# First and last SwiGLU: one 512-column product for the high and low token parts

**Trace summary.** One profiled execution on the slowest core, in us unless ns is written; L12 is line 12 of the kernel. 1 busy time (PEld: TensorE's weight loads), 2 busy tenths in 40 slices (PEclk: granted clock), 3 DMA queues, 4 the chain that ended last, 5 costly groups with the idle time before them and its releaser, 6 DMA issues. The chain is left out here.

```text
span 2243.9 us, 33497 instructions
## 1 busy us (share of the span) xinstructions
PE 2195.9 (98%) x13158; PEld 1893.8 (84%) x13158; DVE 1392.7 (62%) x2125; ACT 937.4 (42%) x1552; POOL 685.3 (31%) x321
## 2 busy tenths in 40 slices
PE   8999999999999999989999999999999999989999
PEld 8988899998888877757788888788888878879998
DVE  4655454478878577675776675687655484347335
ACT  5664455542222255354522223342222254465443
POOL 3433345422222233221122222412222243213444
PEclk9999999999999999999999999999999999999999
DMA  8446545554554322111244533334544262214553
GB/s 304 153 187 244 188 161 196 174 198 175 191 225 163 107 96 78 66 39 38 104 161 147 189 142 120 106 140 170 196 174 162 88 156 88 76 39 167 169 194 110
DMA packets 79579, 329.94 MB, mean 147 GB/s; under 512 B 19088, under 2 KB 29456, under 8 KB 55872
## 3 DMA queue, kind: packets, MB, share of 16 engines
q1 hardware_dynamic: 79424, 327.81, 41.2%
HBM read 326.70 MB, written 1.08 MB: 146 GB/s over the span
## 5 line engine op out<-in xcount | busy, mean ns | idle before, releaser
L2280 POOL TENSOR_TENSOR WL<-WF,WH 128x1024 fp32r<-128x1024 f32 (+1 forms) x244 | 580.8, 2381 | 1347.8 <-ACT WH L1098 1347.4
L554 PE MATMUL ps<-Hh,WH 128*128 128x256 f32 (+1 forms) x2288 | 593.1, 338 | 3.5 <-ACT Hh L1227 1.5
L558 PE MATMUL ps<-Hh,WL 128*128 128x256 f32 (+1 forms) x2288 | 589.5, 337 | 2.6 <-DVE WL L1624 2.1
L562 PE MATMUL ps<-Hl,WH 128*128 128x256 f32 (+1 forms) x2288 | 588.9, 336 | 0.8 <-DVE Hl L1634 0.8
L1098 ACT CAST WH<-WF 128x1024 fp32r<-128x1024 f32 (+2 forms) x501 | 460.9, 957 | 283.7 <-PE ps L562 265.0
L554 PEld LDWEIGHTS ps<-Hh,WH 128*128 128x128 f32 x2288 | 393.8, 190 | 54.9 <-issue 8.0
L558 PEld LDWEIGHTS ps<-Hh,WL 128*128 128x128 f32 x2288 | 394.8, 190 | 49.3 <-DVE WL L1624 3.8
L562 PEld LDWEIGHTS ps<-Hl,WH 128*128 128x128 f32 x2288 | 395.0, 190 | 46.1 <-DVE Hl L1634 1.0
L1702 DVE CUSTOM_DVE_ANT_0 TMP<-AR 128x1024 f32<-128x1024 f32 x216 | 394.9, 1868 | 17.8 <-DMA AR<-in_ada 16.9
L1624 DVE TENSOR_TENSOR WL<-WF,WH 128x1024 fp32r<-128x1024 f32 (+2 forms) x263 | 313.8, 1194 | 101.7 <-ACT WH L1098 101.1
L558 PE MATMUL ps<-HIDh,WL 128*128 128x512 f32 (+1 forms) x880 | 305.4, 347 | 1.6 <-DVE WL L1624 1.6
(11 more groups left out here) (264 smaller groups left out, 2241.2 us busy)
## 6 DMA issues: line engine op xcount, KB each, us to landing
WF<-in_w SPq DMA_DIRECT2D x170, 1024.0 KB, 4.8
AR<-in_ada SPq DMA_DIRECT2D x120, 512.0 KB, 5.7
WF<-in_w SPq DMA_DIRECT2D x80, 704.0 KB, 4.1
AR<-in_piece SPq DMA_DIRECT2D x12, 1024.0 KB, 7.7
AR<-bias_rows SPq DMA_DIRECT2D x12, 256.0 KB, 7.1
AR<-in_rpb SPq DMA_DIRECT2D x12, 256.0 KB, 6.4
AR<-in_cond SPq DMA_DIRECT2D x2, 1024.0 KB, 7.4
X<-in_x SPq DMA_DIRECT2D x2, 512.0 KB, 4.1
```

What stands on the lines that cost most here:

```text
L554: e.matmul(b, h[:, k, col], hi[:, 0:T], start=x == 0, stop=False)
L558: e.matmul(b, l[:, k, col], hi[:, 0:T], start=False, stop=False)
L562: m = e.matmul(b, h[:, k, col], lo[:, 0:T], start=False, stop=x == n - 1)
L2280: e.tensor_tensor(l[:, k0:k1, :], src[:, k0:k1, :], h[:, k0:k1, :].bitcast(F32), ALU.subtract).then_inc(*up("p_lo", ("lo", i, q)))
```

**Timings so far.**

- time before, median of 3 runs: 2248.92 us (2247.44 to 2249.53)
- the profiled execution: 2245.71 us, span 2243.9 us
- granted TensorE clock, mean: 0.998
- TensorE matmul (PE) busy: 2195.9 us (98%)
- TensorE weight load (PEld) busy: 1893.8 us (84%)
- VectorE (DVE) busy: 1392.7 us (62%)
- ScalarE (ACT) busy: 937.4 us (42%)
- GpSimd (POOL) busy: 685.3 us (31%)

**Reference program.**

```python
# first block (f0), h = rmsnorm(x, g_ffn)
g = causal_conv3(h @ w_gate, conv_w, conv_b)
x = x + (silu(g) * (h @ w_up)) @ w_down
# last part of the second block (f21)
xl = post_norm(xl, 0.5 * g3 * swiglu(modulate(xl, sh3, sc3), ffn2_w_in[l], ffn2_w_out[l]))
```

**Modification.** In f0 and f21 the two products with the rounded weights, WH x Hh and WH x Hl, become one of 512 columns: the moving operand takes 256 columns of Hh and 256 of Hl, which now lie in one tensor, and the results fall into the two halves of the PSUM bank. WL x Hh remains a product of 256 columns, and goes into the first half. For the gate and the up tile VectorE sums the two halves with a reduction into SBUF (dve_both) before the tap or the activation reads them; for a down tile it adds the two halves to X one after the other. Left out below: the rest of the tensors' layout, and pe_pair, which is changed as pe_lin is.

```diff
...
+    with nc.sbuf_tensor("H", [P, 2 * KT * T2], F32R) as H_:
...
+    with nc.sbuf_tensor("HID", [P, 2 * HALF * T2], F32R) as HID_:
...
@@ -390,6 +389,7 @@
 
 
     ROUNDED = ("f10", "f20", "f11")
+    BOTH = ("f0", "f21")
 
     def slot_freed(i, q):
 
@@ -533,6 +533,17 @@
         e.matmul(out, lh, rl, start=False, stop=False, skip_group_check=parts)
         return e.matmul(out, ll, rh, start=False, stop=end, skip_group_check=parts)
 
+    def pe_low(e, b, l, hi, first, both):
+        return e.matmul(b[:, 0:S] if both else b, l, hi, start=first, stop=False, skip_group_check=both)
+
+    def pe_wide(e, b, h, hi, lo, first, end, both):
+
+
+        if both:
+            two = view(hi, 0, [lo.offset - hi.offset, 2], [1, S])
+            return e.matmul(b.rearrange("p (x t) -> p x t", x=2), h, two, start=False, stop=end, skip_group_check=True)
+        return e.matmul(b, h, lo, start=False, stop=end)
+
     def pe_lin(e, i, of, T, tiles, fresh=False, mid=None, wide=2, order=None):
 
 
@@ -542,7 +553,8 @@
         kc = (n + 1) // 2
         for c0 in range(0, len(tiles), wide):
             group = tiles[c0:c0 + wide]
-            out = [ps.take(e, t, *freed)[:, 0:T] for t, freed in group]
+            both = group[0][0][0] in BOTH
+            out = [ps.take(e, t, *freed)[:, 0:T2 if both else T] for t, freed in group]
             cols = [slice(P * (c0 + c), P * (c0 + c) + P) for c in range(len(group))]
             for x, k in enumerate(order or range(n)):
                 hi, lo, ready = of[k]
@@ -550,16 +562,16 @@
                     e.wait_ge(*at(("hi", i, int(k >= kc))))
                 if c0 == 0 and fresh:
                     e.wait_ge(*at(ready[0]))
-                for b, col in zip(out, cols):
+                for b, col in zip(out, cols) if not both else ():
                     e.matmul(b, h[:, k, col], hi[:, 0:T], start=x == 0, stop=False)
                 if c0 == 0 and k in (0, kc):
                     e.wait_ge(*at(("lo", i, int(k >= kc))))
                 for b, col in zip(out, cols):
-                    e.matmul(b, l[:, k, col], hi[:, 0:T], start=False, stop=False)
+                    pe_low(e, b, l[:, k, col], hi[:, 0:T], both and x == 0, both)
                 if c0 == 0 and fresh:
                     e.wait_ge(*at(ready[-1]))
                 for c, ((t, _), b, col) in enumerate(zip(group, out, cols)):
-                    m = e.matmul(b, h[:, k, col], lo[:, 0:T], start=False, stop=x == n - 1)
+                    m = pe_wide(e, b, h[:, k, col], hi[:, 0:T], lo[:, 0:T], x == 0, x == n - 1, both)
                     if x == n - 1:
                         over = c0 + c == len(tiles) - 1
                         m.then_inc(*up("tile", ("done", t), *([("end", i)] if over else []),
...
@@ -812,6 +825,8 @@
             pe_ada(e, j)
 
     def gate_tiles(st, n):
+        if st in BOTH:
+            return [((st, "g", n), [(st, "gs", n)]), ((st, "u", n), [(st, "us", n)])]
         return [((st, "g", n), [(st, "ga", n)]), ((st, "u", n), [(st, "m", n)])]
 
     def pe_ffn(e, name, of, T, begun=None):
@@ -1233,10 +1248,10 @@
                 n = HALF * h + j
                 t = HT[n % 4]
                 act_splits(e, CH["f0_gu"][n])
-                e.wait_ge(*at(("done", ("f0", "g", n))))
+                e.wait_ge(*at(("f0", "gs", n)))
                 if n >= 4:
                     e.wait_ge(*at(("f0", "hidl", n - 4)))
-                e.activation(t, ps["f0", "g", n][:, 0:S], ACT.Identity, bias=vec("cb", n), scale=vec("cw2", n)).then_inc(
+                e.activation(t, HT[8 + n % 4], ACT.Identity, bias=vec("cb", n), scale=vec("cw2", n)).then_inc(
                     *up("gate", ("f0", "tap", n)))
                 e.wait_ge(*at(("f0", "conv", n)))
                 e.activation(t, t, ACT.Silu).then_inc(*up("gate", ("f0", "silu", n)))
@@ -1331,10 +1346,14 @@
                 act_splits(e, CH[st + "_gu"][n])
                 if n == 0 and st in ("f10", "f20"):
                     act_cond(e, st)
-                e.wait_ge(*at(("done", (st, "g", n))))
-                if n >= 3:
-                    e.wait_ge(*at((st, "hidl", n - 3)))
-                e.activation(t[:, 0:T], ps[st, "g", n][:, 0:T], ACT.Silu).then_inc(*up("gate", (st, "ga", n)))
+                if st in BOTH:
+                    e.wait_ge(*at((st, "gs", n)))
+                    e.activation(t[:, 0:T], t[:, 0:T], ACT.Silu).then_inc(*up("gate", (st, "ga", n)))
+                else:
+                    e.wait_ge(*at(("done", (st, "g", n))))
+                    if n >= 3:
+                        e.wait_ge(*at((st, "hidl", n - 3)))
+                    e.activation(t[:, 0:T], ps[st, "g", n][:, 0:T], ACT.Silu).then_inc(*up("gate", (st, "ga", n)))
                 e.wait_ge(*at((st, "m", n)))
                 if h and j == 0:
                     e.wait_ge(*at(("end", CH[st + "_dn"][KT - 1])))
@@ -1795,9 +1814,9 @@
             k = 2 * h + j
             dve_low(e, hu[k][1], b[:, S * j:S * j + S], hu[k][0], ("oh", 2 * h + 1), ("ol", k))
 
-    def dve_add(e, j, tile, *events):
+    def dve_add(e, j, tile, *events, part=slice(0, S)):
         e.wait_ge(*at(("done", tile)))
-        e.tensor_tensor(X[:, j, lat], X[:, j, lat], ps[tile][:, 0:S], ALU.add).then_inc(*up("x", *events))
+        e.tensor_tensor(X[:, j, lat], X[:, j, lat], ps[tile][:, part], ALU.add).then_inc(*up("x", *events))
 
     def dve_f0(e):
         for h in range(2):
@@ -1808,15 +1827,18 @@
                 if n == 4:
                     dve_mod_row(e, 5)
                     dve_modulation(e, 0, 0)
+                raw, u = HT[8 + n % 4], HT[4 + n % 4]
+                dve_both(e, "f0", "g", n, raw, "gs", -1)
+                dve_both(e, "f0", "u", n, u, "us", -1)
                 e.wait_ge(*at(("f0", "tap", n)))
-                e.scalar_tensor_tensor(out=t[:, 1:S], in0=ps["f0", "g", n][:, 0:S - 1], scalar=vec("cw1", n), in1=t[:, 1:S],
+                e.scalar_tensor_tensor(out=t[:, 1:S], in0=raw[:, 0:S - 1], scalar=vec("cw1", n), in1=t[:, 1:S],
                                        op0=ALU.mult, op1=ALU.add).then_inc(*up("conv", ("conv1", n)))
                 e.wait_ge(*at(("conv1", n)))
-                e.scalar_tensor_tensor(out=t[:, 2:S], in0=ps["f0", "g", n][:, 0:S - 2], scalar=vec("cw0", n), in1=t[:, 2:S],
-                                       op0=ALU.mult, op1=ALU.add).then_inc(*up("conv", ("f0", "conv", n), ("f0", "ga", n)))
+                e.scalar_tensor_tensor(out=t[:, 2:S], in0=raw[:, 0:S - 2], scalar=vec("cw0", n), in1=t[:, 2:S],
+                                       op0=ALU.mult, op1=ALU.add).then_inc(*up("conv", ("f0", "conv", n)))
+                e.wait_ge(*at(("f0", "us", n)))
                 e.wait_ge(*at(("f0", "silu", n)))
-                e.wait_ge(*at(("done", ("f0", "u", n))))
-                e.tensor_tensor(t, t, ps["f0", "u", n][:, 0:S], ALU.mult).then_inc(*up("gated", ("f0", "m", n)))
+                e.tensor_tensor(t, t, u, ALU.mult).then_inc(*up("gated", ("f0", "m", n)))
                 e.wait_ge(*at(("f0", "hidh", n)))
                 e.tensor_tensor(HIDl[:, j, lat], t, HIDh[:, j, lat].bitcast(F32), ALU.subtract).then_inc(
                     *up("hid_lo", ("f0", "hidl", n)))
@@ -1824,6 +1846,8 @@
                 dve_splits(e, CH["f0_dn"][KT * h + n])
                 if h:
                     e.wait_ge(*at(("f0", "x", 0, n)))
+                dve_add(e, n, ("f0", "d", h, n), ("f0", "xl", h, n), part=con)
+                e.wait_ge(*at(("f0", "xl", h, n)))
                 dve_add(e, n, ("f0", "d", h, n), ("f0", "x", h, n))
         dve_split(e, CH["f10_gu"][1])
         e.wait_ge(*at(("root", "final")))
@@ -1910,6 +1934,10 @@
         e.wait_ge(*at(("done", tile)))
         for x in after:
             e.wait_ge(*at(x))
+        if st in BOTH:
+            e.scalar_tensor_tensor(out=X[:, j, lat], in0=ps[tile][:, con], scalar=MOD[:, l, 8 * g + j, 0:1], in1=X[:, j, lat],
+                                   op0=ALU.mult, op1=ALU.add).then_inc(*up("x", ("half_x", event)))
+            e.wait_ge(*at(("half_x", event)))
         for r in range(T // S):
             c = slice(S * r, S * r + S)
             e.scalar_tensor_tensor(out=X[:, j, c], in0=ps[tile][:, c], scalar=MOD[:, l, 8 * g + j, r:r + 1], in1=X[:, j, c],
@@ -1935,6 +1963,13 @@
         for k in range(2 if AFTER[st] else 4):
             dve_centre(e, st, k, T)
 
+    def dve_both(e, st, what, n, out, event, before):
+
+        e.wait_ge(*at(("done", (st, what, n))))
+        if before >= 0:
+            e.wait_ge(*at((st, "hidl", before)))
+        e.tensor_reduce(out, view(ps[st, what, n], 0, [1, S], [S, 2]), AX.X, ALU.add).then_inc(*up("both", (st, event, n)))
+
     def dve_swiglu(e, st, l, g, T):
         for h in range(2):
             for j in range(HALF):
@@ -1943,9 +1978,17 @@
                 dve_splits(e, CH[st + "_gu"][n])
                 if st in MOD_AT:
                     dve_mod_step(e, st, n if h == 0 else n + KT)
```

(32 more changed lines are left out.)

**Outcome.** The kernel now needs 0.91% more time.

The changed kernel takes 2267.34 us (median; 2265.34 to 2269.77) against 2249.05 us for the kernel before, a ratio of 1.0091 with an interval of [1.0079, 1.0103]: slower by 18.3 us. The profiled execution took 2268.14 us, with a span of 2266.3 us.

The account below looks back on a forecast made before the run. The prediction took TensorE to bound both SwiGLUs before, and the VectorE and ScalarE loop to exceed it in the first afterwards; -6 us (last) and +5 us (first) made about -1 us: 2248 us, range 2239 to 2255.

Parts of the forecast that it names:

- the loop lasts 4.56 + 1.4 = about 6.0 us: First SwiGLU: VectorE and ScalarE's 4.56 us between weight splits plus 1.4 us of sums, above TensorE's 5.52 us a chunk.
- the waits that follow at 11 us: First SwiGLU: TensorE's waits for low weights and at down products, with modulation work, some 11 us against 6.6 gained.
- the forecast had 3.3 us as well: First SwiGLU: TensorE waits roughly 3.3 us for low weights in each half, once the lead is used up.
- a gap of 6.0 - 5.52 = 0.48 us a chunk less a lead: First SwiGLU: loop of about 6.0 us against TensorE's 5.52 us; TensorE waits only after the lead is used up.
- 6.6 us were forecast for each SwiGLU: TensorE in each SwiGLU: about 0.013 us gained per weight tile, 528 tiles, so 6.6 us, or 13.2 us for both.
- The last SwiGLU stayed bound by TensorE, as forecast: Last SwiGLU: the sums, 1.4 us a chunk, fit into VectorE's 2.4 us wait per chunk before the gate product.
- +5 and -6 us: +5 us: first SwiGLU, 11 us of waits against 6.6 gained; -6 us: last SwiGLU, after 0.48 us for one add.

**Why the prediction was wrong.**

The forecast was no change that counts, 2248 us with a range of 2239 to 2255 us. The change made the kernel slower by 18.3 us, to 2267.34 us.

**The main cause, which the forecast missed.** In the first SwiGLU the summed gate lies in SBUF, so the first convolution step on VectorE has both its large operands there. It then waits for the weight split that GpSimd runs beside it on SBUF operands: 1.25 us instead of 0.48 us. This step lies in the loop of VectorE and ScalarE that makes the next low weights, so 0.8 us a chunk go straight to TensorE. With the summed gate put into PSUM, and the same sums, the step took 0.48 us beside GpSimd, the loop 5.87 instead of 6.68 us, and the kernel 2254.8 instead of 2267.3 us: 7.2 us above the kernel before, not 18.3, and just inside the forecast's range. The trace counts the wait as busy time of VectorE, not as idle time, so it shows in a duration and in no list of waits. The step of the forecast that failed is the length of that loop in the first SwiGLU, from one split of the low weights to the next: "the loop lasts 4.56 + 1.4 = about 6.0 us", the old steps plus two sums, where 6.68 us were measured. It carried over the old duration of a step whose operand the change had moved from PSUM to SBUF.

**The loop without that wait was sized rightly.** About 6.0 us were forecast, 5.87 us were measured with the gate in PSUM, against the 5.57 us of TensorE. The forecast put the waits that follow at 11 us. Between the kernel with the gate in PSUM and the one with no gate and up sums, the first SwiGLU differs by 201.7 - 189.9 = 11.8 us: 6.9 us in the gate/up chunks of the first half, where the modulation work lies too, 3.3 us in those of the second, and 1.3 and 0.3 us in the down chunks. For the gate/up chunks of a half the forecast had 3.3 us as well, but from a gap of 6.0 - 5.52 = 0.48 us a chunk less a lead; 11 x 0.30 us without a lead give the same, so this agreement is in part luck.

**TensorE's gain was put too high.** 6.6 us were forecast for each SwiGLU, from 0.119 us for a product of 256 columns and 0.226 us for one of 512, each counted in a stretch without the other (0.013 us for each of 528 tiles would be 6.9 us). The counts were hardly at fault: the starts of products in a row before the change lie 0.120 us apart for 256 columns and 0.227 us for 512 (375 products, 505 to 590 us), 0.347 us for the two. In turns they took 0.348 us in the gate/up chunks and 0.351 us in mean in the down chunks, against 0.360 us for three products of 256 columns: a gain of 5.8 us by these distances. With the sums of gate and up left out, 4.3 us were left of it in the first stage (194.2 to 189.9) and 3.4 us in the last (202.2 to 198.8), for the most part because TensorE met low weights that were not ready. The forecast had no term for these waits.

**The last SwiGLU stayed bound by TensorE, as forecast, but gained little.** The sums fitted into VectorE's idle time, and chunks went from 5.76 to 5.57 us. Yet the stage gained 1.7 us instead of 6: with the change in this stage alone TensorE waited three times, for 1.1 to 1.55 us, for low weights at the stage's start and in its last down products, 4.2 us in all against 1.2 us in two places before, and the kernel took 2246.55 against 2247.54 us, a ratio of 0.9994 [0.9984, 1.0003], no difference that counts.

**The sum as it came out.** By the traces: +21.1 us in the first SwiGLU, -1.7 us in the last, and 2.8 us between them, where nothing was changed. The forecast had +5 and -6 us. Of the 21.1 us, 13.6 go with the gate's place in SBUF (215.3 to 201.7 us). The other 7.5 us are 11.8 us that come with the sums of gate and up, which make the loop longer than TensorE's chunk, less 4.3 us of TensorE's gain.

**What to carry to other kernels.**

When a change moves an operand between PSUM and SBUF, its reader's old duration no longer stands as a price: look at what GpSimd does beside the reader, and whether the reader now has two operands in SBUF. A sum that TensorE no longer makes has to be made on another engine, so compare that engine's loop through its hand-overs, not its busy share, with TensorE's new time per chunk; here VectorE was busy 62% of the whole time before, and still its loop with ScalarE in the first SwiGLU had only 0.91 us of room in a chunk. An engine that is made faster can reach its inputs before they are ready, so do not book its whole gain: of 5.8 us that TensorE won in each SwiGLU, 3.4 to 4.3 us were left with no sums at all.

**What the runs showed of the hardware.**

VectorE's scalar_tensor_tensor of 128x255 took 0.48 us with one operand in PSUM and one in SBUF, whether GpSimd's subtraction ran beside it (17 of 22 times in the kernel before) or not. With both in SBUF it took 0.48 us without that subtraction and 1.25 us in most cases beside it, and it ended 0.27 to 0.30 us after GpSimd did. The Trainium skill's rule on this ("SBUF — State Buffer", section "Who interferes with whom") is for any VectorE instruction with two SBUF inputs and names tensor_tensor; the trace shows it for scalar_tensor_tensor as well. In the same stretch VectorE's reductions out of PSUM, 0.68 us for 128x512, ran beside GpSimd at their usual length.

The block works the other way too. Where VectorE began its split of the low weights first, GpSimd's split of 128x640 took longer by what VectorE still had to do. In the changed kernel it took 1.71 us where VectorE's split ran 0.29 us longer after its start, and 2.32 us where that ran 0.89 us longer: 1.42 and 1.43 us plus the rest. In the kernel before, 1.86 us with 0.43 us left gives 1.43 us again.

```profile
344.60 0.96 DVE L1643 TENSOR_TENSOR WL<-WF,WH 128x768 fp32r<-128x768 f32 x1 [0.31 <-ACT WH L1113]
345.27 1.71 POOL L2323 TENSOR_TENSOR WL<-WF,WH 128x640 fp32r<-128x640 f32 x1 [3.72 <-ACT WH L1113]
...
354.55 0.95 DVE L1643 TENSOR_TENSOR WL<-WF,WH 128x768 fp32r<-128x768 f32 x1
354.61 2.32 POOL L2323 TENSOR_TENSOR WL<-WF,WH 128x640 fp32r<-128x640 f32 x1 [0.88 <-ACT WH L1113]
```
